# Where DVE takes four heads' outputs out of PSUM in a differential attention: behind the step's probability difference, or ahead of it

## The chip, the cores and the metric

The kernel runs on one core of a Trainium2 chip. The metric is the device time of one execution in microseconds (us), over three runs of the kernel before: a median of 966.86, with 966.26 the lowest and 968.1 the highest. Five engines work side by side, each through its own instructions in program order: TensorE (PE, with its weight loads as PEld), VectorE (DVE), ScalarE (ACT), GpSimd (POOL) and SyncE (SP), which here only issues transfers. They hand work to each other by semaphores.

## The reference

Two transformer blocks run one after the other over a sequence of 512 tokens of width 1024, all in float32. The first block is a differential attention and a mixture of 16 experts, the second a mixer of a Fourier branch and a neighbourhood attention. The change touches the first attention alone:

```python
q, k, v = jnp.split(x @ w_in, [2 * H * dh, 4 * H * dh], axis=-1)     # H = 8 heads, dh = 64
...
for s in range(0, T, QBLOCK):                                        # 4 tiles of 128 queries
    e = s + QBLOCK
    sc = jnp.einsum('bqhcd,bkhcd->bhcqk', q[:, s:e], k[:, :e])       # two score maps per head
    sc = jnp.where(dist >= 0, sc - slopes * dist, -jnp.inf)
    p = jax.nn.softmax(sc, axis=-1)
    pd = p[:, :, 0] - lam * p[:, :, 1]                               # the probability difference
    outs.append(jnp.einsum('bhqk,bkhe->bqhe', pd, v[:, :e]))
o = rmsnorm(jnp.concatenate(outs, axis=1), subln) * (1.0 - lambda_init)
return o.reshape(B, T, H * 2 * dh) @ w_out
```

The attention is causal, so tile t of the queries sees (t + 1) * 128 keys, and the work on one head grows with the tile.

## The kernel before

The kernel is written by hand, with a program for each engine. The first attention is a software pipeline of 48 steps (`ATTENTION_STEPS`). A function, `attention_steps(s)`, returns the list of the work in step s, and PE, DVE and ACT each walk through the same lists and do their own part of every entry. So the order of a list is the order of the instructions on each of these engines. There is no scheduler: an engine whose next instruction waits does nothing until it can go on.

A unit m = 8 t + h is head h of query tile t, 32 in all. In step s these entries stand, in this order:

- `v`: PE makes a piece of the value projection of the later tiles (line 860, up to step 15; from step 16 on there is none).
- `scores` of unit s: PE makes the two score maps in PSUM (line 872). DVE adds the distance bias, writes them to `s_buf` and keeps the extremes for the softmax (line 1741). ACT takes the exponentials with their sums (line 1375).
- `pd` of unit s - 1: DVE makes two reciprocals (lines 1747 and 1748), a ratio (line 1749) and the probability difference `pd` (line 1753). The first of them waits for ACT's exponentials. The last signals `pd_ready`.
- `pdT` of unit s - 2: PE waits for `pd_ready` and transposes `pd` (line 784). ACT copies it to `pT` (line 1381).
- `w_out` of piece s - 16: PE makes a piece of the output projection (line 911, from step 16 on).
- `pv` of unit s - 3: PE multiplies `pT` by the values (line 889). Four heads go side by side into one PSUM bank, a buffer `o` of the pair `mm` of two banks, which the value projection and the output projection use in turn with it.
- the entries with a distance `at`, once per tile t, in step 8 t + at: `o_raw0` (6) and `o_raw1` (10), `o_mean` (11), `o_norm` (12), `oT` (14), `x_add0` (19), `x_add1` (23).

`o_raw0` and `o_raw1` are the subject. For each, DVE waits until `pv` has filled a bank with four heads, multiplies the bank by the reciprocals of the softmax sums into `o_sb` and frees the bank (line 1761). The `pv` that fills the bank stands in the same step as the `o_raw`: it is that of unit 8 t + 3 for `o_raw0` and of unit 8 t + 7 for `o_raw1`. From the second tile on, `o_raw0` also waits until PE has transposed the tile before out of `o_sb` (`oT`, the last entry of the same step on PE):

```python
elif name in ("o_raw0", "o_raw1"):
    t, g = m, int(name[-1])
    if t > 0 and g == 0:
        filled(dve, "tp", turn["tp", "oT", 2 * t - 1])
    n = turn["mm", "o", 2 * t + g]
    filled(dve, "mm", n)
```

ACT has a part of `o_raw1` as well: the squares of `o_sb` for the norm (line 1385).

Of the kernel before, what the change touches and what calls it, by code (L numbers as in the profile page):

```python
# [16 lines left out]
TT = SEQ // P  # L17
# [5 lines left out]
HEADS, DH = 8, 64  # L23
# [64 lines left out]
def attention_steps(s):  # L88


    todo = []
    pair, second = divmod(s, 2)
    if s < V_STEPS:
        todo.append(("v", 3 * pair + second))
    if s < TT * HEADS:
        todo.append(("scores", s))
    if 1 <= s <= TT * HEADS:
        todo.append(("pd", s - 1))
    if 2 <= s < TT * HEADS + 2:
        todo.append(("pdT", s - 2))  # L100
    if 16 <= s < TT * HEADS + 16:
        todo.append(("w_out", s - 16))
    if 3 <= s < TT * HEADS + 3:
        todo.append(("pv", s - 3))
    if s < V_STEPS and second:
        todo.append(("v", 3 * pair + 2))
    for name, at in (("o_raw0", 6), ("o_raw1", 10), ("o_mean", 11), ("o_norm", 12), ("oT", 14),
                     ("x_add0", 19), ("x_add1", 23)):
        t, rest = divmod(s - at, HEADS)
        if 0 <= t < TT and rest == 0:  # L110
            todo.append((name, t))
    if s == HEADS * TT + 5:
        todo.append(("ctx", 0))
    if HEADS * TT + 7 <= s < HEADS * TT + 11:
        todo.append(("cxT", s - HEADS * TT - 7))
    if s == HEADS * TT + 8:
        todo.append(("norm2", 0))
    if HEADS * TT + 11 <= s < HEADS * TT + 15:
        todo.append(("xT2", s - HEADS * TT - 11))
    return todo  # L120
# [94 lines left out]
def build(nc, ctx, A, out):  # L215
# [182 lines left out]
    for s in range(ATTENTION_STEPS):  # L398
        for name, m in attention_steps(s):
            if name == "scores":  # L400
                book("sc", "scores", m)
            elif name == "v" and m % 4 == 0:
                book("mm", "proj", UNITS_FIRST + m // 4)
            elif name == "pdT":
                book("tp", "pdT", m)
            elif name == "pv" and m % 4 == 0:
                book("mm", "o", m // 4)
            elif name == "oT":
                book("tp", "oT", 2 * m)
                book("tp", "oT", 2 * m + 1)  # L410
            elif name == "w_out" and m % 4 == 0:
                book("mm", "w_out", m // 4)
            elif name == "xT2":
                book("tp", "xT2", 2 * m)
                book("tp", "xT2", 2 * m + 1)
            elif name == "cxT":
                book("tp", "cxT", m)
# [353 lines left out]
    def _(pe):  # L771
# [77 lines left out]

        for s in range(ATTENTION_STEPS):  # L850
            for name, m in attention_steps(s):
                t, h = divmod(m, HEADS)
                if name == "v":
# [448 lines left out]
    def _(act):  # L1302
# [62 lines left out]
        S.activation(lam[:, 2:4], lam[:, 0:2], ACT.Exp).then_inc(lam_exp, 1)  # L1365
        for s in range(ATTENTION_STEPS):
            for name, m in attention_steps(s):
                t, h = divmod(m, HEADS)
                if name == "v" and m % 4 == 3:
# [1100 lines left out]
```

## Time and profile before

| | before |
|---|---|
| median of three runs | 966.86 us |
| the profiled execution's own time | 966.5 us |
| its span, from the first instruction to the last | 964.7 us |
| PE busy | 932.3 us (97%) |
| DVE busy | 318.3 us (33%) |
| ACT busy | 217.3 us (23%) |
| POOL busy | 122.0 us (13%) |

The attention steps lie between about 161 and 312 us of the span. A row of the timeline gives the start in us, the duration in us, the engine, the line, the operation, what it writes and reads, and how many instructions are merged in it; a bracket at the end gives how long the engine had stood idle before it and what ended that. Most fp32 matmuls show as two instructions each. A matmul row's end is modelled and it overlaps the start of the next, so places on PE are compared start to start.

### The profile page before, as it was taken

The page shows a single profiled execution, that of the slowest core. Times are in us where ns is not written, and L with a number is a line of the kernel's source. Part 1 is how long each engine was busy: PE and PEld are TensorE (multiplying, and loading weights), DVE is VectorE, ACT ScalarE, POOL GpSimd, SP SyncE. Part 2 cuts the span into 40 slices and gives each one's busy share as a digit, 9 for nine tenths or more (in the row PEclk, how much of TensorE's full clock was granted, in tenths as well). Part 3 has the DMA queues.
Part 4 walks back from the last instruction along what each step waited for, and adds up shares of the span by engine and source line. Part 5 has one row for each costly group of instructions (what it writes and reads, how often), then busy time and mean ns, then how long its engine had stood idle before and what let it go on. Part 6 is the DMA issues. An engine that isn't in the chain of part 4 may idle for free.

```text
span 964.7 us, 12669 instructions
## 1 busy us (share of the span) xinstructions
PE 932.3 (97%) x5258; PEld 479.6 (50%) x5258; DVE 318.3 (33%) x744; ACT 217.3 (23%) x471; POOL 122.0 (13%) x109
## 2 busy tenths in 40 slices
PE   7999999999999899999999999999999999899998
PEld 3444444445555443333333333334688888645543
DVE  2312111346673461110110010037635542544421
ACT  2122112345454210010010110124202012532310
POOL 2222111000001210000000000033202211600000
PEclk9999999999999999999999999999999999989999
DMA  9928519114000727999999999961472013500002
GB/s 329 282 95 277 204 52 341 74 62 200 1 30 16 259 77 297 368 398 402 422 410 430 421 414 411 386 211 43 114 177 101 23 44 85 177 1 1 1 12 77
DMA packets 54233, 186.32 MB, mean 193 GB/s; under 512 B 13968, under 2 KB 14624, under 8 KB 47904
## 3 DMA queue, kind: packets, MB, share of 16 engines
q1 hardware_dynamic: 45776, 160.31, 44.7%
q0 software_dynamic: 4912, 18.36, 5.0%
q10 hardware_dynamic: 3488, 6.82, 1.8%
q8 instruction: 43, 0.70, 0.3%
q14 instruction: 14, 0.11, 0.0%
HBM read 168.70 MB, written 16.79 MB: 192 GB/s over the span
## 4 chain that ended last, share of the span: by engine, by line
PE 86%; DVE 6%; ACT 2%; POOL 2%; DMA 2%; issue 1%; ACTq 0%; DVEq 0%; SPq 0%; POOLq 0%
PE psum L1011 17%; PE psum L813 13%; PE psum L1184 12%; PE psum L1032 8%; PE psum L784 6%; PE psum L1196 6%; PE psum L911 5%; PE psum L860 4%; PE psum L872 2%; PE psum L889 2%; PE psum L1253 1%; PE psum L938 1%; PE psum L1283 1%; PE psum L845 1%; POOL qk_st L2269 1%
## 5 line engine op out<-in xcount | busy, mean ns | idle before, releaser
L1011 PE MATMUL psum<-ring,buf_a 128*32 128x512 f32 x1536 | 167.5, 593 | 3.3 <-DVE buf_a L1923 3.3
L813 PE MATMUL psum<-ring,buf_b 128*128 128x512 f32 x288 | 129.9, 603 | 1.7 <-DMA ring<-in_da_w_in 1.7
L1011 PEld LDWEIGHTS psum<-ring,buf_a 128*32 128x32 f32 x1536 | 50.7, 110 | 110.7 <-issue 110.7
L813 PEld LDWEIGHTS psum<-ring,buf_b 128*128 128x128 f32 x288 | 53.9, 193 | 67.7 <-issue 65.5
L1032 PE MATMUL psum<-ring,buf_c 128*32 128x512 f32 x768 | 84.7, 594 | 0.0
L2269 POOL TENSOR_TENSOR qk_st<-qk_st,half 128x8 f32<-128x8 f32 x26 | 43.6, 1677 | 166.2 <-DVE qk_st L2001 70.0
L911 PE MATMUL psum<-ring,buf_b 128*128 128x512 f32 x128 | 61.1, 604 | 0.0
L1196 PE MATMUL psum<-ring,buf_b 128*128 128x512 f32 x128 | 56.2, 595 | 1.7 <-DVE buf_b L2239 1.5
L1943 DVE TENSOR_TENSOR buf_c<-buf_c,psum 128x512 f32<-128x512 f32 x12 | 13.1, 1094 | 121.0 <-PE psum L1011 61.1
L1032 PEld LDWEIGHTS psum<-ring,buf_c 128*32 128x32 f32 x768 | 23.8, 110 | 52.7 <-issue 52.7
L1923 DVE TENSOR_TENSOR buf_a<-psum,gain 128x512 f32<-128x512 f32 x24 | 15.5, 686 | 104.2 <-PE psum L784 104.2
L1375 ACT ACTIVATE s_buf<-s_buf,nmx 128x128 f32<-128x128 f32 (+3 forms) x64 | 35.4, 554 | 58.9 <-DVE nmx L1741 58.9
L860 PE MATMUL psum<-ring,buf_b 128*128 128x512 f32 x96 | 44.7, 598 | 2.6 <-DVE o_sb L1761 1.8
L1741 DVE CUSTOM_DVE_ANT_0 s_buf<-psum,g_x 128x128 f32<-128x128 f32 (+3 forms) x64 | 28.9, 489 | 45.8 <-PE psum L872 45.7
L1196 PEld LDWEIGHTS psum<-ring,buf_b 128*128 128x128 f32 x128 | 23.9, 190 | 31.9 <-issue 28.9
L2331 POOL DMA_INDIRECT buf_b<-xn_d,idx x12 | 11.4, 948 | 215.3 <-PE psum L784 197.1
L2054 DVE TENSOR_TENSOR s_buf<-s_buf,psum 128x512 f32<-128x512 f32 x31 | 21.3, 687 | 48.1 <-PE psum L1184 46.5
L1184 PE MATMUL psum<-ring,buf_a 128*128 128x256 f32 x160 | 35.7, 379 | 0.0
L784 PEld LDWEIGHTS psum<-ident,pd 128*128 128x128 f32 x184 | 21.5, 141 | 27.6 <-issue 23.4
L1678 DVE TENSOR_REDUCE qk_st<-pT 128x8 f32<-128x512 f32 x16 | 11.0, 686 | 72.0 <-ACT pT L1332 72.0
L1332 ACT ACTIVATE pT<-psum,rstd 128x512 f32<-128x512 f32 x16 | 11.0, 687 | 98.0 <-PE psum L813 98.0
L784 PE MATMUL psum<-ident,pd 128*128 128x128 f32 x184 | 31.4, 282 | 1.6 <-DVE pd L2008 1.6
(294 smaller groups left out, 1193.8 us busy)
## 6 DMA issues: line engine op xcount, KB each, us to landing
ring<-in_moe_w_gate SPq DMA_DIRECT2D x16, 2048.0 KB, 11.0
ring<-in_moe_w_up SPq DMA_DIRECT2D x16, 2048.0 KB, 13.1
ring<-in_moe_w_down SPq DMA_DIRECT2D x16, 2048.0 KB, 13.0
ring<-in_w_in SPq DMA_DIRECT2D x7, 2048.0 KB, 9.7
ring<-in_w_ada SPq DMA_DIRECT2D x6, 2048.0 KB, 8.1
ring<-in_da_w_in SPq DMA_DIRECT2D x5, 2048.0 KB, 20.3
y_d<-ring POOLq DMA_DIRECT2D x1, 5632.0 KB, 23.0
y_d<-buf_b ACTq DMA_DIRECT2D x11, 512.0 KB
```

The lines of the kernel that those rows point to most:

```text
L784: last = transpose(buf("tp", n)[:, g * P:(g + 1) * P], block_in, ident[:])
L813: last = mm(buf("mm", n), hT[:, k, t * P:(t + 1) * P], slot(W_IN + c)[:, k, :], start=(k == 0), stop=(k == KD - 1))
L860: last = mm(buf("mm", n), hT[:, k, t * P:(t + 1) * P], slot(W_IN + c)[:, k, :], start=(k == 0), stop=(k == KD - 1))
L911: last = mm(buf("mm", n), oT[:, k, t * P:(t + 1) * P], slot(W_OUT + c)[:, k, :], start=(k == 0), stop=(k == KD - 1))
L1011: last = mm(buf("mm", n)[rows, :], xgT[:, s % 4, k, rows], slot(moe_load(q, m, r))[:, k, :], start=(k == 0), stop=(k == KD - 1))
L1032: last = mm(buf("sc", n)[rows, m, :], hidT[:, s % 3, f * P + SUB * j:f * P + SUB * (j + 1)], slot(moe_load(q, 2, r), FC)[:, f, m * CH:(m + ...
L1184: last = mm(out_bank[:, a * 256:(a + 1) * 256], still, moving, start=(k == 0), stop=(k == KD // 2 - 1))
L1196: last = mm(buf("sc", n)[:, a, :], mixT[:, k, t * P:(t + 1) * P], w[:, k, :], start=(k == first), stop=(k == first + 3))
L1375: last = S.activation(sc, sc, ACT.Exp, bias=nmx[:, m % 2, c:c + 1], scale=-1.0, accum_out=den[:, m % 2, c:c + 1])
L1741: last = V.tensor_tensor_reduce(out=s_buf[:, b, c, 0:w], in0=buf("sc", n)[:, c, 0:w], in1=dist[:, 512 - w:512], scale=-2.0 ** -(h + 1), sc ...
L2054: V.tensor_tensor(two(part[out]) if dst is None else dst, two(part[left]), two(bank(j, step)), ALU.add).then_inc(sum_done, 1)
L2269: G.tensor_tensor(dst, src, half[:, 0:width], ALU.pow).then_inc(signal, 1)
```

## The change

`o_raw0` and `o_raw1` leave the list of entries at the end of a step and stand between `scores` and `pd` instead:

```diff
     if s < TT * HEADS:
         todo.append(("scores", s))
+    for name, at in (("o_raw0", 6), ("o_raw1", 10)):
+        t, rest = divmod(s - at, HEADS)
+        if 0 <= t < TT and rest == 0:
+            todo.append((name, t))
     if 1 <= s <= TT * HEADS:
         todo.append(("pd", s - 1))
...
-    for name, at in (("o_raw0", 6), ("o_raw1", 10), ("o_mean", 11), ("o_norm", 12), ("oT", 14),
+    for name, at in (("o_mean", 11), ("o_norm", 12), ("oT", 14),
                      ("x_add0", 19), ("x_add1", 23)):
```

Nothing is added or removed, on any engine, and PE, POOL and SP keep their order. DVE's order changes in steps 6, 10, 14, 18, 22, 26 and 30. In step 34, the eighth, there is neither a `scores` nor a `pd`, and the order stays. ACT's order changes in steps 10, 18 and 26.

DVE in step 18 before: the scores of unit 18, the difference `pd` of unit 17, and then `o_raw1` of tile 1 (the row on `o_sb`), which waits for the bank that PE fills.

```order
L1741 ISA s_buf,nmx<-psum,g_x 128x384 [waits pd_ready,sc_full0]
L1741 ISA nmx 128x1
L1741 ISA s_buf,nmx<-psum,g_x 128x384
L1741 ISA nmx 128x1
L1747 RECIPROCAL rden<-den 128x1 [waits exp_ready]
L1748 RECIPROCAL ratio<-den 128x1
L1749 SCALAR_TENSOR_TENSOR ratio<-den,lam,ratio 128x1 [waits dve_done]
L1753 SCALAR_TENSOR_TENSOR pd<-s_buf,ratio 128x384 [waits tp_full1,dve_done]
L1761 TENSOR_TENSOR o_sb<-psum,rden 128x512 [waits mm_full1]
```

The same step of the changed kernel, whose lines are four higher:

```order
L1745 ISA s_buf,nmx<-psum,g_x 128x384 [waits pd_ready,sc_full0]
L1745 ISA nmx 128x1
L1745 ISA s_buf,nmx<-psum,g_x 128x384
L1745 ISA nmx 128x1
L1765 TENSOR_TENSOR o_sb<-psum,rden 128x512 [waits mm_full1]
L1751 RECIPROCAL rden<-den 128x1 [waits exp_ready]
L1752 RECIPROCAL ratio<-den 128x1
L1753 SCALAR_TENSOR_TENSOR ratio<-den,lam,ratio 128x1 [waits dve_done]
L1757 SCALAR_TENSOR_TENSOR pd<-s_buf,ratio 128x384 [waits tp_full1,dve_done]
```

The four instructions of `pd` now stand behind the one that waits for `mm_full1`.

PE around the same place, in the kernel before and unchanged since. The rows begin with the scores of step 18, its transposes, the piece of the output projection and the `pv` of unit 15 that fills the bank; then comes step 19, whose transposes wait for the `pd` of unit 17.

```order
L872 MATMUL psum<-buf_d,buf_c 128x384 [waits sc_free0]
L872 MATMUL psum<-buf_d,buf_c 128x384
L784 MATMUL psum<-ident,pd 128x128 [waits tp_free0,pd_ready]
L784 MATMUL psum<-ident,pd 128x128 x2
L911 MATMUL psum<-ring,buf_b 128x512 x2
L889 MATMUL psum<-buf_a,pT 128x128 [waits tp_free1]
L889 MATMUL psum<-buf_a,pT 128x128
L872 MATMUL psum<-buf_d,buf_c 128x384 [waits sc_free1]
L872 MATMUL psum<-buf_d,buf_c 128x384
L784 MATMUL psum<-ident,pd 128x128 [waits tp_free1,pd_ready]
L784 MATMUL psum<-ident,pd 128x128 x2
```

Between the `pv` that DVE's `o_raw1` waits for and the transposes that wait for `pd`, PE has only the two score products of step 19.

## Rows read from the trace of the kernel before

**Rows 1.** The page: the span, and the busy time of each engine.

```profile
span 964.7 us, 12669 instructions
...
PE 932.3 (97%) x5258; PEld 479.6 (50%) x5258; DVE 318.3 (33%) x744; ACT 217.3 (23%) x471; POOL 122.0 (13%) x109
```

**Rows 2.** PE's longest wait in the attention: us, times, longest.

```profile
PE psum L860 <- DVE o_sb L1761: 1.8, 1, 1.8
```

**Rows 3.** Two stretches: length, busy time of each engine, granted clock, DMA.

```profile
core 0: us, PE busy (x) PEld busy (x) DVE busy (x) ACT busy (x) POOL busy (x), PEclk, DMA share, GB/s
200.00:203.00 3.00, 1.20 (x5) 0.53 (x5) 1.88 (x9) 2.36 (x6) 0.00 (x0) 1.00 0.00 0
221.00:297.00 76.00, 76.00 (x350) 42.80 (x349) 48.06 (x155) 36.86 (x95) 3.27 (x2) 1.00 0.18 70
```

**Rows 4.** Timeline of DVE, steps 6 and 10.

```profile
185.25 0.68 DVE L1761 TENSOR_TENSOR o_sb<-psum,rden 128x512 f32<-128x512 f32 x1
...
200.35 0.16 DVE L1747 RECIPROCAL rden<-den 128x1 f32<-128x1 f32 x1
...
200.86 0.48 DVE L1753 SCALAR_TENSOR_TENSOR pd<-s_buf,ratio 128x256 f32<-128x256 f32 x1
201.26 0.68 DVE L1761 TENSOR_TENSOR o_sb<-psum,rden 128x512 f32<-128x512 f32 x1
```

**Rows 5.** Timeline of PE, steps 7, 10 and 11.

```profile
186.56 0.33 PE L784 MATMUL psum<-ident,pd 128*128 128x128 f32 x1
...
199.82 0.39 PE L889 MATMUL psum<-buf_a,pT 128*128 128x128 f32 x2
202.00 1.98 PE L860 MATMUL psum<-ring,buf_b 128*128 128x512 f32 x4 [1.80 <-DVE o_sb L1761]
```

**Rows 6.** Timeline of DVE, steps 14 and 18.

```profile
220.51 0.69 DVE L1761 TENSOR_TENSOR o_sb<-psum,rden 128x512 f32<-128x512 f32 x1 [1.22 <-PE psum L784]
...
233.97 0.16 DVE L1747 RECIPROCAL rden<-den 128x1 f32<-128x1 f32 x1
...
234.48 0.62 DVE L1753 SCALAR_TENSOR_TENSOR pd<-s_buf,ratio 128x384 f32<-128x384 f32 x1
235.64 0.69 DVE L1761 TENSOR_TENSOR o_sb<-psum,rden 128x512 f32<-128x512 f32 x1 [0.54 <-PE psum L889]
```

**Rows 7.** Timeline of PE, steps 14 and 15, then 18 to 19.

```profile
218.21 0.60 PE L784 MATMUL psum<-ident,o_sb 128*128 128x128 f32 x4
219.81 0.66 PE L784 MATMUL psum<-ident,o_sb 128*128 128x128 f32 x4 [1.01 <-ACT pT L1381]
...
222.75 0.44 PE L784 MATMUL psum<-ident,pd 128*128 128x128 f32 x2
...
234.99 0.61 PE L889 MATMUL psum<-buf_a,pT 128*128 128x128 f32 x4
...
236.38 0.55 PE L784 MATMUL psum<-ident,pd 128*128 128x128 f32 x3
...
238.48 0.83 PE L889 MATMUL psum<-buf_a,pT 128*128 128x128 f32 x6
```

**Rows 8.** Timeline of DVE, steps 22, 26 and 30.

```profile
251.55 0.69 DVE L1761 TENSOR_TENSOR o_sb<-psum,rden 128x512 f32<-128x512 f32 x1 [1.64 <-PE psum L784]
...
265.92 0.75 DVE L1753 SCALAR_TENSOR_TENSOR pd<-s_buf,ratio 128x512 f32<-128x512 f32 x1
...
267.15 0.69 DVE L1761 TENSOR_TENSOR o_sb<-psum,rden 128x512 f32<-128x512 f32 x1 [0.48 <-PE psum L889]
...
285.07 0.69 DVE L1761 TENSOR_TENSOR o_sb<-psum,rden 128x512 f32<-128x512 f32 x1 [1.60 <-PE psum L784]
```

**Rows 9.** Timeline of PE: the transposes of `pd` in steps 23, 27 and 31.

```profile
252.29 0.55 PE L784 MATMUL psum<-ident,pd 128*128 128x128 f32 x3
...
268.10 0.66 PE L784 MATMUL psum<-ident,pd 128*128 128x128 f32 x4
...
286.02 0.66 PE L784 MATMUL psum<-ident,pd 128*128 128x128 f32 x4
```

**Rows 10.** Timeline of ACT, step 18: the squares of `o_sb`.

```profile
236.36 1.06 ACT L1385 ACTIVATE buf_b<-o_sb 128x1024 f32<-128x1024 f32 x1 [0.61 <-DVE o_sb L1761]
```

## The prediction

> **What bounds the kernel.** I read the page first, for the engine that is never free: PE is busy for 932.3 of 964.7 us [rows 1], so time is lost or won where PE stands still. The list of PE's waits inside the attention comes next, since the change lies there. The longest is 1.8 us, once, for DVE's `o_sb`, the operation that the change moves [rows 2]. Then the stretches: from 221 to 297 us PE is busy for 76.00 of 76.00 us [rows 3]. Four of the seven steps in which DVE's order changes (18, 22, 26 and 30) lie in that stretch, where there is no wait to win back, and any wait that arises is new. Last I read the timelines of DVE and PE side by side at each `o_raw`, for two things: had DVE stood idle before it (then it can't start earlier, wherever it stands in the list), and how soon behind it does PE ask for the `pd` that it is now put ahead of.
>
> **Step 10, the gain.** PE's `pv` starts at 199.82 and takes 0.39, so the bank is full at 200.21 [rows 5]. DVE comes free from its scores at 200.35, makes the `pd` of unit 9 first and starts `o_raw1` only at 201.26 [rows 4]. PE goes on at 202.00, after 1.80 us of idleness, because the value projection of step 11 needs that bank [rows 5]. Put first, `o_raw1` starts at 200.35 and ends at 201.03; PE follows 0.06 us behind (201.26 + 0.68 = 201.94, against 202.00), at 201.09. **Term 1: -0.91 us.** The price is a later `pd` of unit 9: it and `o_raw1` change places without a gap, so both are done at about 201.94. PE wants that `pd` only in step 11, behind the value product, which starts at 201.09 and takes 1.98: 203.07 at the earliest. Covered.
>
> **Steps 6 and 14, nothing.** In step 6 the two also change places: the pair ends at 185.25 + 0.68 = 185.93 [rows 4], and PE wants `pd` at 186.56 [rows 5]. Nothing is bought, as no PE wait hangs on this bank. In step 14 DVE had stood idle for 1.22 us before 220.51 [rows 6], until the `oT` transposes had read `o_sb`, so the start doesn't move, and the `pd` of unit 13 is put behind it. From the start of an `o_raw` the next instruction begins 0.61 us later: `pd` began 0.40 before its successor and lasted 0.48, an overlap of 0.08, and 0.69 - 0.08 = 0.61 [rows 4]. The chain of `pd` takes 0.51 to the start of its last instruction (200.35 to 200.86), and 0.48 for that [rows 4]. So `pd` is ready at 220.51 + 0.61 + 0.51 + 0.48 = 222.11. PE wants it at 222.75 [rows 7], since a value product still stands in front. Covered by 0.64 us, and if that cover were gone it would cost the same kind of stall as below.
>
> **Steps 18, 22, 26 and 30, the loss.** From step 16 on no value product stands at the head of a step. In step 18 DVE had its `pd` of unit 17 done at 234.48 + 0.62 = 235.10 and stood idle for 0.54 us until PE's `pv` had filled the bank; `o_raw1` started at 235.64 [rows 6]. PE's `pv` started at 234.99, and PE wanted that `pd` at 236.38 [rows 7], 1.28 us after it was there. Now the idle time lies ahead of `pd`: `o_raw1` starts at 235.64 as before, the chain of `pd` at 236.25, its last instruction at 236.76, and it ends at 237.38. PE can start its transposes at 237.44 instead of 236.38: 1.06 us. They block the rest of PE's queue, the output projection and `pv`, and PE is the engine that sets the end. The other three steps by the same sum (0.61 + 0.51 + pd + 0.06):
>
> - Step 22: 251.55 + 1.80 = 253.35 against 252.29, 1.06 us [rows 8, 9].
> - Step 26, with `pd` of 0.75: 267.15 + 1.93 = 269.08 against 268.10, 0.98 us [rows 8, 9].
> - Step 30: 285.07 + 1.93 = 287.00 against 286.02, 0.98 us [rows 8, 9].
>
> **Term 2: +4.08 us.** A group of transposes after a wait shows 0.66 us where one without shows 0.60 [rows 7]; I take 0.06 for each of four new waits. **Term 3: +0.24 us.** Its bounds are 0 (the longer row is only how an end is modelled) and 0.10, by which the first product after a wait may be longer (four halves of 1.98 us [rows 5]); that is 0 to 0.4 us in all.
>
> **What follows behind a stall.** DVE comes to the scores of step 19 at about 237.30 (the chain's end at 237.38, less the overlap of 0.08), still inside PE's stall, which ends at 237.44. From then on PE itself is 1.06 us late, so DVE isn't further behind it than it was. On ACT the squares move ahead of the copy of `pT` in steps 10, 18 and 26. In step 18 they end at 236.36 + 1.06 = 237.42 [rows 10]; a copy as long as the squares themselves would be done at 238.48, where PE wants it [rows 7] even without its stall. Nothing is lost there. The granted clock stayed at 1.00, its higher level of 2.4 GHz, through 3 us in which PE was busy for 1.20 [rows 3]; the new waits are shorter, so I charge nothing for it.
>
> The sum is -0.91 + 4.08 + 0.24 = +3.41 us. Against the profiled execution's 966.5 that is 969.9. The median of the runs shown lies 0.36 higher, at 966.86, and gives **970.3 us**.
>
> **The skill weighed here.** The rows say that the bank can't be read earlier in four of the steps, as DVE was idle until 235.64, 251.55, 267.15 and 285.07 [rows 6, 8]. The Trainium skill (PSUM — Partial Sum Buffer, Summary: rules for kernel authors) says to evacuate PSUM promptly. By that rule alone the time would be 966.0, a gain of 0.91. The Trainium skill (Perfetto Trace Analysis, Tensor Engine Instruction) also says that DVE and ACT work through a strict first-in first-out queue. That one speaks against the change, and by it the time would be 970.3. This trace sides with the second wherever DVE was idle before `o_raw`.
>
> **The rivals.**
>
> *Forecast: four new stalls of about 1 us, 970.3 us. Chance 0.78.*
>
> *Rival A, not slower: only the bank matters, 966.86 - 0.91 = 966.0 us.* The place is the same transposes in steps 19, 23, 27 and 31. It decides for this rival if PE doesn't need `pd` before 237.44, 253.35, 269.08 and 287.00, for instance because the scores of the next step take longer than the start-to-start distances say. For it speaks that the one bank wait is real. Against it speaks that about 1 us of cover would have to be found in each of four places, in a stretch without PE idleness. Chance 0.07.
>
> *Rival B, partly given back: 968.4 us.* Some later wait of PE ends at a time of its own (a weight transfer, GpSimd) and swallows part of the shift. Half of the net effect would be left, +1.7. For it speaks that behind the attention PE does wait for other engines. Against it speaks that these waits start from PE's own results, and that a transfer that was early stays early. Chance 0.08.
>
> *Rival C, a cascade: 972.4 us.* DVE, already late, meets the long entries of steps 19 and 27 (`o_mean`, `x_add0`), and PE stalls at the next `pd` as well. The price is one more stall of about 1.05 us in each, 3.41 + 2.1 = +5.5. For it speaks that DVE is 48.06 us busy in these 76 [rows 3], and denser in those two steps. Against it speaks that `pd` was 1.28 us early in step 18 and that PE's own delay adds to that cover. Chance 0.07.
>
> **How the numbers follow.** A measurement of this kernel tells about 0.2% from no change, 1.9 us either way: faster is below 964.9, slower above 968.8. The forecast and rival C are slower, rival A is same, rival B lies on the boundary and goes half to each. That is 0.89 slower and 0.11 same; I move 0.03 of the slower part to same, for terms that are each a little too large, and 0.02 to faster, for a second bank wait that I don't see. Faster 0.02, same 0.14, slower 0.84. The range goes from rival B's 968.4 (which is also the forecast with one stall fewer and 0.9 us for smaller terms and the spread of the runs) up to the restart's upper bound, a single further stall and half a microsecond of spread (970.3 + 0.2 + 1.05 + 0.5, 972.0). It leaves out A, C and half of B, 0.18 in all.
>
> **What would show it.** In the changed kernel PE's wait of 1.80 us in step 11 should be about 0.9. The list of waits should have four new ones of PE's L784 for DVE's `pd`, about 1 us each (counted from the modelled end of the row before, so possibly 0.9), in steps 19, 23, 27 and 31 and none in 7, 11 and 15. DVE's `o_raw` should start as far behind PE's `pv` as before, 0.04 to 0.05, except in step 10. The end of the attention should come about 3.4 us later, and everything behind it by the same amount. Fewer or shorter stalls at L784 mean term 2 is wrong; a shift at the end of the attention that is gone at the end of the kernel means rival B.

## The result, and the profile after

The changed kernel takes 969.25 us (median of 14 runs, 967.59 to 970.21), the kernel before 966.49 us beside it (14 runs, 964.65 to 968.68). The ratio is 1.0026, with a 95% interval from 1.0017 to 1.0034: slower, by about 2.5 us by the ratio and 2.76 us by the medians. A second set on another occasion gave 969.02 us (12 runs) against 966.60 (17 runs), ratio 1.0023 [1.0012, 1.0034].

The page of the changed kernel, span and busy times. Every engine does the same work as before within 0.7 us, and the span is 2.1 us longer [rows 1].

```profile
span 966.8 us, 12669 instructions
...
PE 931.6 (96%) x5258; PEld 479.2 (50%) x5258; DVE 317.9 (33%) x744; ACT 217.2 (22%) x471; POOL 122.1 (13%) x109
```

PE's waits inside the attention, from 160 to 320 us. The bank wait of step 11 has gone from 1.8 to 0.9 us, and four waits for DVE's `pd` are new [rows 2].

```profile
PE psum L788 <- DVE pd L1757: 3.7, 4, 1.0
PE psum L788 <- ACT pT L1385: 1.0, 1, 1.0
PE psum L864 <- DVE o_sb L1765: 0.9, 1, 0.9
PE psum L864 <- ACT buf_a L1325: 0.8, 1, 0.8
```

The stretches that answer to [rows 3]. What took 76.00 us between 221 and 297 is now spread over 80, with PE busy for 76.25. The granted clock is 1.00 in both.

```profile
200.00:203.00 3.00, 2.11 (x11) 1.11 (x12) 2.21 (x9) 2.23 (x6) 0.00 (x0) 1.00 0.00 0
221.00:301.00 80.00, 76.25 (x350) 42.79 (x349) 48.90 (x159) 36.89 (x95) 3.27 (x2) 1.00 0.17 66
```

Step 10, first DVE, then PE, answering to [rows 4, 5]. Everything up to here lies 0.93 us later in this execution than in the one before: PE's wait of 0.78 us in step 8 ends at 190.54 here and at 189.61 before. That is not the change's doing, as a second profile of the changed kernel has this mark at 189.31. From that mark to the start of the value piece of step 11 it is 11.49 us, where it was 12.39: 0.90 us won.

```profile
201.28 0.69 DVE L1765 TENSOR_TENSOR o_sb<-psum,rden 128x512 f32<-128x512 f32 x1
```

```profile
190.54 1.98 PE L864 MATMUL psum<-ring,buf_b 128*128 128x512 f32 x4 [0.78 <-ACT buf_a L1325]
...
200.75 0.39 PE L893 MATMUL psum<-buf_a,pT 128*128 128x128 f32 x2
202.03 1.98 PE L864 MATMUL psum<-ring,buf_b 128*128 128x512 f32 x4 [0.89 <-DVE o_sb L1765]
```

Steps 18 and 19 on DVE, answering to [rows 6]. DVE stands idle for 1.59 us where it was 0.54, `o_raw1` starts no earlier against PE, and the chain of `pd` follows it.

```profile
235.66 0.69 DVE L1765 TENSOR_TENSOR o_sb<-psum,rden 128x512 f32<-128x512 f32 x1 [1.59 <-PE psum L893]
236.27 0.15 DVE L1751 RECIPROCAL rden<-den 128x1 f32<-128x1 f32 x1
...
236.77 0.62 DVE L1757 SCALAR_TENSOR_TENSOR pd<-s_buf,ratio 128x384 f32<-128x384 f32 x1
237.53 0.56 DVE L1745 CUSTOM_DVE_ANT_0 s_buf<-psum,g_x 128x384 f32<-128x384 f32 x1
```

PE: the `pv` of step 18, and the transposes of `pd` in steps 19, 23, 27 and 31, answering to [rows 7, 9]. Each has a wait in front that it did not have.

```profile
235.01 0.61 PE L893 MATMUL psum<-buf_a,pT 128*128 128x128 f32 x4
...
237.44 0.55 PE L788 MATMUL psum<-ident,pd 128*128 128x128 f32 x3 [0.98 <-DVE pd L1757]
...
254.37 0.55 PE L788 MATMUL psum<-ident,pd 128*128 128x128 f32 x3 [0.98 <-DVE pd L1757]
...
271.15 0.66 PE L788 MATMUL psum<-ident,pd 128*128 128x128 f32 x4 [0.90 <-DVE pd L1757]
...
290.04 0.66 PE L788 MATMUL psum<-ident,pd 128*128 128x128 f32 x4 [0.90 <-DVE pd L1757]
```

Start to start, from 202.03 on against 202.00 before, the four cost 1.03, 1.02, 0.97 and 0.97 us, 3.99 in all. With the 0.90 won, the stretch from the end of PE's wait in step 8 to the end of its long wait behind the attention steps should be 3.09 us longer. It is 3.07 us longer: 322.30 - 190.54 = 131.76 against 318.30 - 189.61 = 128.69.

That last wait, and what follows it, is where the two profiled executions differ once more. First before, then after.

```profile
318.30 0.88 PE L784 MATMUL psum<-ident,buf_c 128*128 128x128 f32 x6 [2.22 <-DVE buf_c L1725]
319.01 3.13 PE L911 MATMUL psum<-ring,buf_b 128*128 128x512 f32 x4
321.94 1.30 PE L784 MATMUL psum<-ident,buf_c 128*128 128x128 f32 x6
```

```profile
322.30 0.88 PE L788 MATMUL psum<-ident,buf_c 128*128 128x128 f32 x6 [2.21 <-DVE buf_c L1729]
323.01 1.88 PE L915 MATMUL psum<-ring,buf_b 128*128 128x512 f32 x4
324.73 0.82 PE L788 MATMUL psum<-ident,buf_c 128*128 128x128 f32 x6
```

The same work takes 3.13 + 1.30 us in the one and 1.88 + 0.82 in the other, 1.73 us more. Over the 5.7 us behind the wait the granted clock was 0.70 before and 1.00 after. A mean of 0.70 is a stretch at the lower level of 1.2 GHz inside one at 2.4.

```profile
318.30:324.00 5.70, 5.70 (x19) 3.32 (x20) 2.59 (x4) 0.96 (x2) 1.11 (x3) 0.70 0.97 326
```

```profile
322.30:328.00 5.70, 5.70 (x27) 3.64 (x28) 2.64 (x5) 1.33 (x3) 1.12 (x3) 1.00 0.94 321
```

So these two executions are apart by 0.93 + 3.07 = 4.00 us at the wait, by 2.31 us at a mark behind it (PE's next wait, 336.23 and 338.54), and by 2.1 us at the end. The difference of the two spans is less than what the change costs, and the reason lies behind the attention, where one of the two executions met the lower clock and the other did not.

### The profile page after: what moved, and what is told of

It is laid out like the page before. It is cut to its first block, busy times and chain, and to the rows that moved or that the text cites. A ratio compares the mean times of both kernels' runs of the same rounds, so it can differ in the third digit from the quotient of the medians.

```text
span 966.8 us, 12669 instructions
## 1 busy us (share of the span) xinstructions
PE 931.6 (96%) x5258; PEld 479.2 (50%) x5258; DVE 317.9 (33%) x744; ACT 217.2 (22%) x471; POOL 122.1 (13%) x109
## 4 chain that ended last, share of the span: by engine, by line
PE 85%; DVE 7%; ACT 2%; DMA 2%; POOL 2%; issue 1%; ACTq 0%; DVEq 0%; SPq 0%; POOLq 0%
PE psum L1015 17%; PE psum L817 13%; PE psum L1188 12%; PE psum L1036 8%; PE psum L788 6%; PE psum L1200 6%; PE psum L915 5%; PE psum L864 4%; PE psum L876 2%; PE psum L893 2%; PE psum L1257 1%; PE psum L942 1%; PE psum L1287 1%; PE psum L849 1%; POOL qk_st L2273 1%
```

## The experiments

"Shift" below is the length from the end of PE's wait of 0.78 us in step 8 to the end of its wait for `buf_c` behind the attention steps, against 128.69 us in the kernel before. It comes from one profile of each kernel, and it leaves out both what differs between executions in the first 190 us and the clock behind the attention. It begins behind step 6, so that step is looked at by itself.

**Step 10 alone.** The kernel before, with an `o_raw` list between `scores` and `pd` for the steps in `EARLY` only. The list at the end of the step keeps the others:

```diff
+EARLY = (10,)
...
+    for name, at in (("o_raw0", 6), ("o_raw1", 10)):
+        t, rest = divmod(s - at, HEADS)
+        if s in EARLY and 0 <= t < TT and rest == 0:
+            todo.append((name, t))
...
-        if 0 <= t < TT and rest == 0:
+        if 0 <= t < TT and rest == 0 and not (name in ("o_raw0", "o_raw1") and s in EARLY):
```

> Only o_raw1 of the first tile moves (step 10); the other seven stay where they were. My theory: only PE's wait for the bank shrinks, from 1.80 to 0.89 us as in the changed kernel, no new wait of PE for pd, so -0.9 us (about -0.1%, hardly to be told by times, but to be seen in the trace). Rival: the gain comes from the moves taken together, and alone step 10 brings nothing (the wait stays at 1.8).

PE's waits in the attention, 160 to 315 us. The bank wait is 0.9 us, and none is for `pd`:

```profile
PE psum L791 <- ACT pT L1388: 1.0, 1, 1.0
PE psum L867 <- DVE o_sb L1768: 0.9, 1, 0.9
PE psum L867 <- ACT buf_a L1328: 0.8, 1, 0.8
```

The shift is 318.05 - 190.25 = 127.80, -0.89 us: the gain belongs to this move alone. The whole kernel takes 964.55 us (11 runs) against 966.65 (23 runs), ratio 0.9979 [0.9970, 0.9988]. That is 2.1 us, more than the trace holds; the section on the runs' clock comes back to it.

**Steps 18, 22, 26 and 30 alone.** The same edit with `EARLY = (18, 22, 26, 30)`.

> Only the four moves of steps 18, 22, 26 and 30. My theory: four PE waits of 0.98, 0.98, 0.90 and 0.90 us for pd as in the changed kernel, the bank wait of step 11 back at 1.80, and +4.0 us (+0.4%) over the kernel before. Rival, that something behind the attention gives part of it back for good: +4.0 at the end of the attention but about +2.3 or less over the whole kernel.

```profile
PE psum L791 <- DVE pd L1760: 3.7, 4, 1.0
PE psum L867 <- DVE o_sb L1768: 1.8, 1, 1.8
```

The four waits are those of the changed kernel (0.98, 0.98, 0.90 and 0.90 us), the bank wait is back at 1.8, and the shift is 322.69 - 190.01 = 132.68, +3.99 us. The whole kernel: 970.68 us (5 runs), ratio 1.0045 [1.0032, 1.0058], +4.0 us. PE did need `pd` in all four places, so rival A falls. Nothing behind the attention gives anything back for good: rival B falls.

**Steps 6 and 14 alone.** `EARLY = (6, 14)`.

> Only o_raw0 of steps 6 and 14 is early. My theory: the waits of PE in the attention are those of the kernel before (0.78, 1.80, 1.01 us) and none is new, as pd is still done 0.5 and 0.6 us ahead of PE's transposes: 0 +- 0.1 us between step 8 and the attention's end. Rival: step 14, where o_raw0 waits for the oT transposes at the end of the step, delays step 15's scores on DVE and shows as a PE wait.

The waits of PE in the attention are 1.8, 1.0 and 0.8 us, the same three as before, and the shift is 318.43 - 189.73 = 128.70, +0.01 us. That tells of step 14. For step 6, PE goes from a value piece of an early step to the mark in step 8 in 189.73 - 166.16 = 23.57 us, and in the kernel before in 189.61 - 166.04 = 23.57. Nothing, as summed. The one run took 966.56 us.

**ACT in its old order.** In the changed kernel the squares become an entry of their own at the end of the step, so that only DVE's order differs from before:

```diff
-                elif name == "o_raw1":
+                elif name == "squares":
                     drained(act, "mm", turn["mm", "o", 2 * m + 1])
```

> The changed kernel, with ACT's squares left behind the copy of pT as before, so that only DVE's order differs from before. My theory: ACT's move costs and brings nothing, the same five waits of PE (0.89 and 0.98, 0.98, 0.90, 0.90) to 0.02 us. Rival, that part of the waits comes through ACT: then those of steps 19 and 27, where the squares stand, get shorter and those of 23 and 31 don't.

The waits are 0.89, 0.98, 0.98, 0.90 and 0.90 us and the shift 322.57 - 190.76 = 131.81, +3.12, against +3.07 with ACT's move. ACT's part costs nothing that a profile can tell. The one run took 970.18 us.

**The dose.** Only `o_raw1` of steps 18 and 26, once ahead of `pd` as in the change (`EARLY = (18, 26)`), and once ahead of the scores of its step as well:

```diff
+    for name, at in (("o_raw0", 6), ("o_raw1", 10)):
+        t, rest = divmod(s - at, HEADS)
+        if s in EARLY and 0 <= t < TT and rest == 0:
+            todo.append((name, t))
     if s < TT * HEADS:
         todo.append(("scores", s))
```

> Only o_raw1 in steps 18 and 26, ahead of pd as in the changed kernel; the half dose of e7_head. My theory: PE waits of 0.98 us in step 19 and 0.90 in step 27 and none else that is new, +2.0 us over before, where the head of the step cost 1.93 and 2.12 in the same two places. Rival, a cascade, in which o_mean and x_add0 of steps 19 and 27 make PE wait once more: +3 us or more.

> Only o_raw1 in steps 18 and 26, and put one place further ahead, in front of the scores of its step as well (on ACT the squares too). My theory, by the same sum: DVE has the scores' 0.96 and 1.23 us more to do between pv and pd, so PE waits about 2.0 us in step 19 and 2.2 us in step 27 (start to start), +4.2 us over before. Rival, a stall of a fixed size per move: 1.0 each, +2.0.

PE in steps 19 and 27, first ahead of `pd`, then at the step's head:

```profile
239.03 0.55 PE L791 MATMUL psum<-ident,pd 128*128 128x128 f32 x3 [0.98 <-DVE pd L1760]
...
271.68 0.66 PE L791 MATMUL psum<-ident,pd 128*128 128x128 f32 x4 [0.90 <-DVE pd L1760]
```

```profile
238.71 0.55 PE L791 MATMUL psum<-ident,pd 128*128 128x128 f32 x3 [1.93 <-DVE pd L1760]
...
272.58 0.66 PE L791 MATMUL psum<-ident,pd 128*128 128x128 f32 x4 [2.12 <-DVE pd L1760]
```

The shifts are 321.90 - 191.22 = 130.68, +1.99, and 322.80 - 189.95 = 132.85, +4.16 us. Each wait grows by what DVE has to do between PE's `pv` and `pd`: with two score maps of 128x384 more, 0.96 us, the wait of step 19 is 0.95 longer. There is no third wait in either kernel: rival C falls. Whole kernels: 967.85 us (10 runs), ratio 1.0019 [1.0009, 1.0030], and 972.03 us (4 runs), ratio 1.0055 [1.0040, 1.0069]. The second is about 1 us above its shift. Its profile has one more stretch at the lower clock, behind a wait of PE of 1.99 us near 654 us. In the other eleven profiles this wait takes 0.85 to 1.85 us, and no such stretch follows it.

**The cover.** The changed kernel, with PE's piece of the output projection ahead of the transposes in the four steps that stall, and the same edit on the kernel before as a control:

```diff
+WOUT_FIRST = (19, 23, 27, 31)
...
+    if 16 <= s < TT * HEADS + 16 and s in WOUT_FIRST:
+        todo.append(("w_out", s - 16))
     if 2 <= s < TT * HEADS + 2:
         todo.append(("pdT", s - 2))
-    if 16 <= s < TT * HEADS + 16:
+    if 16 <= s < TT * HEADS + 16 and s not in WOUT_FIRST:
         todo.append(("w_out", s - 16))
```

> The changed kernel, and in steps 19, 23, 27 and 31 PE does its piece of the output projection (1.72 us) ahead of the transposes instead of behind them. My theory, that it is the missing cover between pv and the transposes that costs: the four waits for pd vanish, as 1.72 is more than 1.06. But DVE stays late by about 0.85 us, and in steps 20 and 28 the output projection needs the bank that x_add0 frees at the end of that backlog: new waits of about 0.8 and 0.55 us there. In all -0.9 + 1.35 = +0.5 us over before. Rival, that moving DVE's instructions costs by itself wherever PE stands: the waits stay, +3.1 us.

> The kernel before, with PE's piece of the output projection ahead of the transposes in steps 19, 23, 27 and 31: the control for e5_cover, with DVE untouched. My theory: pd is there 1.28 us early in either order, so no wait of PE for pd and no difference, within 0.3 us. Rival, that the order of PE's work costs by itself (the kernel with both edits came out 1 us above my sum): +0.5 to +1 us here as well.

PE's waits in the attention in the first:

```profile
PE psum L920 <- DVE x L1788: 1.5, 2, 0.9
PE psum L793 <- ACT pT L1390: 1.0, 1, 1.0
PE psum L869 <- DVE o_sb L1770: 0.9, 1, 0.9
PE psum L869 <- ACT buf_a L1330: 0.8, 1, 0.8
PE psum L793 <- DVE pd L1762: 0.3, 1, 0.3
```

The four waits are gone and two others stand in steps 20 and 28, for `x_add0`, of 0.89 and 0.56 us, as written down. A third of 0.28 us, for `pd` in step 32, I had not seen. The control's shift is 318.57 - 189.74 = 128.83, +0.14, and its time 966.64 us (10 runs), ratio 1.0007 [0.9998, 1.0016]. So the order of PE's work costs nearly nothing by itself, and the waits hang on DVE's lateness. My sum was still off: about +0.5 expected, 320.76 - 190.28 = 130.48 measured, +1.79, with 967.29 us (12 runs), ratio 1.0016 [1.0006, 1.0026]. Start to start against the control the three waits cost 1.02, 0.72 and 0.45 us, more than their brackets, which count from the modelled end of the row before. With the control's 0.14 and the 0.90 won that makes +1.43. The last 0.36 us stands in the rows right behind two of the waits. From the start of the output projection in step 28 to the `pv` behind it the control takes 274.77 - 273.05 = 1.72 us and this kernel 276.24 - 274.42 = 1.82. From the transposes of step 32 to the `pv` behind them it is 291.53 - 289.37 = 2.16 against 293.71 - 291.29 = 2.42. What makes these rows longer, no run shows.

**A version that beats both.** Only step 10's `o_raw1` is early, and PE does the scores ahead of the first value piece in steps 8 and 11, where that piece waits for its bank:

```diff
-    if s < V_STEPS:
+    if s < V_STEPS and s not in (8, 11):
         todo.append(("v", 3 * pair + second))
     if s < TT * HEADS:
         todo.append(("scores", s))
+    if s in (8, 11):
+        todo.append(("v", 3 * pair + second))
```

> A version meant to beat both: only step 10's o_raw1 is early, and in steps 8 and 11 PE does its scores ahead of the first value piece, since that piece waits 0.78 and 0.89 us for its bank there. By the start-to-start distances the scores (0.63 us) go into each of these waits: about 0.15 and 0.26 are left, so -0.9 - 1.2 = -2.1 us against before (-0.2%). Rival, that the wait goes elsewhere, to the claim of a score bank or to pd: then the 1.2 doesn't come and it stays at -0.9.

PE's waits in the attention, and the timeline of PE at the two places:

```profile
PE psum L793 <- ACT pT L1390: 1.0, 1, 1.0
PE psum L869 <- DVE o_sb L1770: 0.3, 1, 0.3
```

```profile
189.44 0.70 PE L881 MATMUL psum<-buf_d,buf_c 64*128 64x256 f32 x4
190.28 1.98 PE L869 MATMUL psum<-ring,buf_b 128*128 128x512 f32 x4
...
200.03 0.70 PE L881 MATMUL psum<-buf_d,buf_c 64*128 64x256 f32 x4
200.99 1.98 PE L869 MATMUL psum<-ring,buf_b 128*128 128x512 f32 x4 [0.26 <-DVE o_sb L1770]
```

From the transposes of step 7 (187.23 here, 186.56 in [rows 5]) to the wait at the attention's end it is 316.46 - 187.23 = 129.23 us against 131.74, -2.5 us where -2.1 was expected. About 0.3 us of the rest stands in the rows next to the two waits. The value piece takes 1.82 us from its start to the next row's here, where it took 1.91 with step 10 alone, and the transposes of `pd` are 0.05 us shorter, in both places. The kernel takes 963.74 us (12 runs) against 966.34 (29 runs), ratio 0.9976 [0.9968, 0.9985].

**The runs' clock.** The changed kernel once more, beside the kernel before on one chip:

> The changed kernel once more, on one chip with the kernel before, so that the runs of both can be set side by side at the same mean granted clock. My theory: the attention costs 3.1 us in every run, and PE's clock, which falls behind a wait at the attention's end in some runs and not in others, adds about 1.5 us to those of either kernel: +3.1 us both among the runs at 0.996 and among those at 0.994 to 0.995, and +2.5 to +3.5 over all. Rival, that the later end of the attention saves the clock for good: then the difference at equal clock is 3.1 but the changed kernel has clearly fewer runs at the lower clock, and the medians differ by 2.5 or less.

Its shift is 321.09 - 189.31 = 131.78, +3.09 us, to 0.02 that of the first profile, although this execution does have the slow stretch behind the wait. Each run comes with its mean granted clock, and the runs fall into two groups by it, those of 0.996 and more and those of 0.995 and less. The table takes the kernel before from the three sets of runs beside the experiments, and the changed kernel from its two sets:

| | runs at 0.996 and more (mean us) | runs at 0.995 and less (mean us) |
|---|---|---|
| kernel before, 69 runs | 25 (965.38) | 44 (966.93) |
| changed kernel, 26 runs | 15 (968.40) | 11 (970.06) |
| difference | 3.0 | 3.1 |

(The printed means have three digits; a run printed as 0.995 or 0.996 near the edge can stand on either side.) Within a group the change costs what the attention shows, 3.0 to 3.1 us. That is over all chips; on the one chip of this set alone the differences are 2.6 us (8 runs against 4) and 3.4 us (4 against 13). The cover experiment tells the same: on its chip the medians differ by 0.64 us, the two groups by 1.8 and 1.9, and its shift is +1.79. Over all, the kernel before has 64% of its runs in the lower group and the changed one 42%, and at about 1.6 us between the groups that hides 0.3 us. Step 10 alone had 1 run of 11 there, which is why it looks 2.1 us faster: its runs of the upper group have a median of 964.45 against 965.42, 0.97 us.

The expectation above was missed in one part. The medians of this set differ by 2.42 us and not by 2.5 to 3.5, and the changed kernel has 4 of 12 runs in the lower group against 13 of 17, which is what the rival names. But the saving is not for good, as the profile of this very set has the slow stretch. The profile of the kernel before has it too, so these two can be compared throughout. This one is 0.30 us earlier at the mark in step 8, 2.79 later at the wait (321.09 and 318.30), 2.79 later at the mark behind it (339.02 and 336.23), and 2.8 longer in all. Nothing behind the attention takes from the shift.

The shares differ between kernels by more than chance easily explains, also among kernels on one and the same chip, and not simply with how late the attention ends. Few runs fall into the lower group with step 10 alone (1 of 11, shift -0.89), with the cover (4 of 12, +1.79) and at the half dose (2 of 10, +1.99), and many in the kernel before (44 of 69), in the control (8 of 10, +0.14), in the best version (9 of 12) and with the four moves alone (4 of 5, +3.99). What decides it stays open. Of the twelve profiles taken of all kernels, eight show the fall behind this wait (the kernel before, and the second profile of the changed one, among them) and four don't, and the wait is 2.2 to 2.3 us long in all twelve.

## Why the prediction was right, and where it was off

The forecast was slower, 970.3 us, range 968.4 to 972.0. Measured: 969.25.

- **Step 10, term 1, -0.91 us.** Held: -0.90 in the changed kernel, -0.89 with the move alone. DVE starts `o_raw1` as soon as it is free, and PE's wait is 0.89 instead of 1.80.
- **Steps 6 and 14, nothing.** Held: +0.01 us alone. Step 15 has a value product in front of its transposes, and the cover of 0.64 us did its work: in the changed kernel that `pd` was done at 221.64 + 0.48 = 222.12, 0.66 us before PE wanted it at 222.78.
- **Steps 18, 22, 26 and 30, term 2, +4.08 us.** Held in mechanism and nearly in size: 3.99 us, both in the changed kernel and alone. The place was the one foretold (the transposes of `pd` one step later), the releaser too (DVE's `pd`), and `o_raw` started no earlier against PE's `pv`. The dose shows that the wait is made of DVE's work between `pv` and `pd`, and the cover experiment that it is paid only where PE has too little to do in between.
- **Term 3, +0.24 us for four restarts.** Missed: it measured about 0 (3.07 us for the whole stretch, against 3.09 from the starts alone). The reading behind it was wrong. I took 0.66 us for transposes behind a wait and 0.60 for others, but the rows of steps 27 and 31 in [rows 9] are 0.66 us long with no wait in front. In the changed kernel they are 0.66 and those of steps 19 and 23 are 0.55, all as before. That such a cost exists where the rows are short without a wait, the cover experiment shows (0.10 and 0.26 us behind two of its waits), but the four places of the change are not of that kind.
- **What follows behind a stall.** DVE came to the scores of step 19 at 237.53, not 237.30, of which 0.02 is the executions' offset: they wait for `pd_ready`, a semaphore of DVE's own last instruction, and start 0.14 us behind its end instead of 0.08 before it. It cost nothing here, for PE was stalled until 237.44 and its own scores had long been done. In the cover experiment PE wasn't late, and DVE worked almost without a break from these scores to the `x_add0` that PE waited for, so there it is part of the 0.89 us.
- **The clock, charged with nothing.** Right for the four new waits, in and around which the clock stayed at 1.00, and incomplete for the kernel: behind the existing wait of 2.2 us it falls in some executions and not in others, which moves a run by more than a term of this sum.
- **The sum and its base.** The sum was +3.41, the attention shows +3.07, and the medians +2.76. The base was the median of three runs, 966.86, where 14 runs give 966.49. Of the 1.05 us between 970.3 and 969.25, 0.37 is the base and 0.34 terms 2 and 3 with the rest of the stretch. The 0.3 that is left is of the size that the different shares of runs at the lower clock give; for these 14 runs of the kernel before the clock is not known, so that part is not shown.
- **The number of rival B.** Half of the net effect on the base is 966.86 + 1.7 = 968.6, not 968.4. The lower end of the range was also reached by another sum, and nothing hangs on the difference here.

The Trainium skill (PSUM — Partial Sum Buffer, Summary: rules for kernel authors) says to evacuate PSUM promptly. In this kernel an earlier place in the list brought an earlier evacuation of use in step 10 alone, 0.90 us. The Trainium skill (Perfetto Trace Analysis, Tensor Engine Instruction) says that DVE's queue is strictly first-in first-out. The trace agrees: DVE stood idle for 1.59 us before `o_raw1` in step 18, with a `pd` behind it whose inputs were ready, and in none of the five steps in which DVE had been idle before `o_raw` (14, 18, 22, 26 and 30) did the early place bring it forward.

## What to carry to other kernels

Moving an instruction forward in an engine's order helps only where the engine was busy before it. Where the engine had stood idle waiting for its input, the move turns that idle time from behind other work to in front of it, and whoever waits for that work pays the idle time, the instruction's length and the chain behind it, less the cover it had. Read both from the timeline for every occurrence: here one of seven moves gained 0.9 us, two did nothing, and four lost 1.0 each, so the best version makes one of them. And for effects of 0.1 to 0.3%, compare a stretch between two of the bounding engine's own marks, or runs of equal granted clock, before trusting a difference of medians.

## What the runs showed of the hardware

- Behind the same wait of PE of 2.2 to 2.3 us the granted clock went to its lower level for a while in some executions and not in others of the same kernel (the two profiles of the changed kernel differ in it), for 1.7 us of extra time. Waits of 0.9 to 2.1 us in the attention were followed by no such stretch in any profile, but one of 1.99 us near 654 us was, in the profile with `o_raw1` at the head of the step.
- How long behind its releaser a DVE instruction began, where that was the DVE instruction right before it, differed by the pair. The scores, which wait for `pd_ready`, began 0.14 us behind the end of `pd` (236.77 + 0.62 = 237.39, against 237.53), in all four places of the changed kernel. The ratio and `pd` itself, which wait for `dve_done`, began 0.03 us behind the end of the one before (236.52 + 0.22 = 236.74, against 236.77). One without such a wait began about 0.08 us before that end.
- The bracket of a PE wait understates its cost, by 0.04 to 0.07 us before the transposes (0.98 against 1.03 and 1.02, 0.90 against 0.97) and by 0.13 to 0.17 in the cover experiment, as it counts from the modelled end of the row before. Behind two waits of the cover experiment the rows themselves were longer as well, by 0.10 and 0.26 us.
